# Third pair of score banks in the first attention chunk, an earlier k tile, and ratio copies on VectorE

## The diff under test

Four things. In chunk 0 (U < 128) the scores go to three pairs of banks in turn (0, 2 and 6) and run three slots ahead. The k tile of head 1 of sequence 0 is loaded at step 36 of the 66 of the q/k stage, and no longer behind the last steps of that stage. Its place in SBUF held the norm factors (`P_RS`) of the q/k stage, so for sequence 0 these move to a place inside the gate region at offset 69120. For heads of chunk 0 (H < 8) the ratio copy runs on VectorE, not ScalarE. The other eleven chunks keep their banks, loads and copies.

```diff
@@ -55,7 +55,7 @@
 P_YC, P_YS = 47104, 47616
 P_SQ = (87552, 49152)
 P_ROT = (26624, 30720)
-P_RS = (52736, 53760)
+P_RS = ((69120, 70144), (52736, 53760))
 Z_BANKS = (0, 1, 2, 4)
 
 B_S, B_O = 4, 5
@@ -82,6 +82,10 @@
             self.count[name] = self.count.get(name, 0) + by
             self.value[(kind,) + key] = (name, self.count[name])
         self.steps.append((kind, key, info))
+
+
+def score_bank(U):
+    return (0, 2, 6)[U % 3] if U < 128 else 2 * (U % 2)
 
 
 def ring_pieces(nseq):
@@ -385,7 +389,7 @@
         def scores(upto):
             while scored[0] <= upto:
                 U = scored[0]
-                put("score", U, b=2 * (U % 2))
+                put("score", U, b=score_bank(U))
                 scored[0] += 1
 
         def norm_tail(H):
@@ -423,7 +427,7 @@
         if more or s + 1 == nseq:
             at(base + D["gates"] + D["frc"], lambda: put("frc_in", g, sem="frc", by=16))
         at(base + D["gates"] - D["hc"], lambda: put("hc_in", g, sem="hc", by=16))
-        if qc == 0:
+        if qc == 0 and g > 0:
             at(base + 1, lambda: put("k_in", 8 * g + 1, sem="kd1", by=16))
         if more:
             at(base + 113, lambda: load_qk(8 * g + 8))
@@ -435,11 +439,12 @@
             at(base + nslot - D["xl"], lambda: [x_load(s + 1, t) for t in (2, 3, 4)])
             at(base + nslot - D["xt0"], lambda: a0_tr(s + 1, 0))
             at(base + nslot - D["xt1"], lambda: a0_tr(s + 1, 1))
-        scores(128 * g + 1)
+        lead = 3 if g == 0 else 2
+        scores(128 * g + lead - 1)
         credit = 0.0
         for i in range(nslot):
             if i < 128:
-                put("exp", 128 * g + i, b=2 * (i % 2))
+                put("exp", 128 * g + i, b=score_bank(128 * g + i))
             run_events()
             if i < D["gates"]:
                 if late and i % 11 == 0:
@@ -459,7 +464,7 @@
                     wdone((g, "g", t // 4), "gate", g, t)
             if i % 2 == 1:
                 if i + 2 < 128:
-                    scores(128 * g + i + 2)
+                    scores(128 * g + min(i + lead, 127))
                 if i % 16 == 1 and 16 < i <= 129:
                     for j in range(8):
                         put("sums", 8 * (8 * g + i // 16 - 1) + j)
@@ -677,6 +682,8 @@
                 load_qk(8 * g)
             if tau == 36:
                 put("q_in", 8 * g + 1, sem="qd1", by=16)
+                if s == 0:
+                    put("k_in", 1, sem="kd1", by=16)
             wpump()
             cur[0] += 1
         assert dft is None
@@ -1163,10 +1170,10 @@
                     if P >= 2:
                         act.wait_ge(*after("qm1", s, P - 2))
                         act.wait_ge(*after("qm2", s, P - 2))
-                    act.activation(out=ovf(P_RS[P % 2], 1024), in_=bank(3), func=AF.Ln, bias=epsc, scale=1.0)._wait_ge(*after("ss", s, P)).then_inc(S["qln"], 1)
+                    act.activation(out=ovf(P_RS[s > 0][P % 2], 1024), in_=bank(3), func=AF.Ln, bias=epsc, scale=1.0)._wait_ge(*after("ss", s, P)).then_inc(S["qln"], 1)
                 elif kind == "qexp":
                     s, P = key
-                    act.activation(out=ovf(P_RS[P % 2], 1024), in_=ovf(P_RS[P % 2], 1024), func=AF.Exp, scale=-0.5)._wait_ge(*after("qln", s, P)).then_inc(S["qexp"], 1)
+                    act.activation(out=ovf(P_RS[s > 0][P % 2], 1024), in_=ovf(P_RS[s > 0][P % 2], 1024), func=AF.Exp, scale=-0.5)._wait_ge(*after("qln", s, P)).then_inc(S["qexp"], 1)
                 elif kind == "exp":
                     U, = key
                     gp, u, b = U // 2, U % 2, a["b"]
@@ -1197,7 +1204,7 @@
                     if H > 1:
                         act.wait_ge(*after("oep", H - 2))
                     act.activation(out=ovf(O_EE[H % 2], 256), in_=ovf(O_L, 256), func=AF.Exp, bias=lneps, scale=2.0)._wait_ge(*after("cln", H)).then_inc(S["ceps"], 1)
-                elif kind == "ccp":
+                elif kind == "ccp" and key[0] >= 8:
                     H, = key
                     if H > 0:
                         act.wait_ge(*after("comb1", 8 * H - 1))
@@ -1322,7 +1329,7 @@
                     if P >= 4:
                         v.wait_ge(*after("qk_out", s, P - 4, 1))
                     v.wait_ge(*after("qsub", s, P))
-                    v.tensor_tensor(out=qk_store(P, 0), in0=rot(P, 0), in1=ovf(P_RS[P % 2], 1024), op=ALU.mult)._wait_ge(*after("qexp", s, P)).then_inc(S["qm1"], 1)
+                    v.tensor_tensor(out=qk_store(P, 0), in0=rot(P, 0), in1=ovf(P_RS[s > 0][P % 2], 1024), op=ALU.mult)._wait_ge(*after("qexp", s, P)).then_inc(S["qm1"], 1)
                 elif kind == "csub":
                     H, = key
                     if H > 0:
@@ -1334,6 +1341,11 @@
                         v.wait_ge(*after("cmm", H - 1))
                     v.scalar_tensor_tensor(out=ovb(O_CX, 512).rearrange("p (q c) -> p q c", q=4), in0=ovf(O_CE, 256).unsqueeze(1).to_broadcast([128, 4, 128]),
                                            scalar=neglam, in1=quad.unsqueeze(2).to_broadcast([128, 4, 128]), op0=ALU.mult, op1=ALU.mult)._wait_ge(*after("cexp", H)).then_inc(S["cx"], 1)
+                elif kind == "ccp" and key[0] < 8:
+                    H, = key
+                    if H > 0:
+                        v.wait_ge(*after("comb1", 8 * H - 1))
+                    v.tensor_copy(out=ovb(O_C, 512), in_=bank(B_S))._wait_ge(*after("cmm", H)).then_inc(S["ccp"], 1)
                 elif kind == "comb1":
                     gp, = key
                     lo = plo(gp)
@@ -1425,7 +1437,7 @@
                     if P >= 4:
                         pool.wait_ge(*after("qk_out", s, P - 4, 1))
                     pool.wait_ge(*after("qadd", s, P))
-                    pool.tensor_tensor(out=qk_store(P, 1), in0=rot(P, 1), in1=ovf(P_RS[P % 2], 1024), op=ALU.mult)._wait_ge(*after("qexp", s, P)).then_inc(S["qm2"], 1)
+                    pool.tensor_tensor(out=qk_store(P, 1), in0=rot(P, 1), in1=ovf(P_RS[s > 0][P % 2], 1024), op=ALU.mult)._wait_ge(*after("qexp", s, P)).then_inc(S["qm2"], 1)
                 elif kind == "osq":
                     H, = key
                     if H > 0:
@@ -1536,7 +1548,7 @@
                     sp.dma_start(out=ovb(O_QD[H % 2], 512), in_=q_d[h][:, (g % NTC) * 512:(g % NTC + 1) * 512]).then_inc(S["qd%d" % (H % 2)], 16)
                 elif kind == "k_in":
                     H, = key
-                    if H % 32 == 1:
+                    if H % 32 == 1 and H > 1:
                         sp.wait_ge(*after("qm1", H // 32, NP - 1))
                         sp.wait_ge(*after("qm2", H // 32, NP - 1))
                     sp.dma_start(out=ovb(O_KD[H % 2], 2048), in_=k_d[H % 8]).then_inc(S["kd%d" % (H % 2)], 16)
```

## What the kernel has to compute

```python
h = rmsnorm(x, g_mix)
q, k, v, f = split(h @ w_in)                  # 1024, 1024, 1024, 512 columns
q = rope(rmsnorm(q, g_q)); k = rope(rmsnorm(k, g_k))   # 16 maps of 64 columns
# 8 heads with two maps each, value of 128 columns
p = softmax(q k^T / 8)                        # for each map, 2048 x 2048
a = p[:, :, 0] - lam * p[:, :, 1]
o = rmsnorm(a @ v, g_sub)                     # per head
attn_out = o @ w_attn_br
four_out = real(fft2(f)) @ w_four_br
gates = sigmoid(h @ w_gate + b_gate)
x = x + (gates[0] * attn_out + gates[1] * four_out) @ w_out
y = x + square(relu(rmsnorm(x, g_mlp) @ w_up)) @ w_down
```

## The kernel as it stood

| what | before |
|---|---|
| median time | 4131.73 us (4130.54 to 4226.02, 3 runs) |
| the profiled execution | 4132.14 us, its span 4130.6 us on the slowest core |
| PE busy in the span | 3905.5 us (95%) |
| ScalarE (ACT) busy in the span | 2563.8 us (62%) |
| VectorE (DVE) busy in the span | 2413.7 us (58%) |
| 280 to 300 us: PE, ACT busy; DMA share | 6.70, 11.40 us of 20; 0.97 |
| 300 to 320 us: PE, ACT busy; DMA share | 6.72, 5.03 us of 20; 1.01 |
| 380 to 400 us: PE, ACT busy; DMA share | 14.00, 17.62 us of 20; 1.00 |
| 480 to 500 us: PE, ACT busy; DMA share | 19.22, 9.28 us of 20; 0.69 |

### One profiled run, no edit

The page is one execution under the profiler, slowest core; times in us unless marked ns, Lnnn a source line. Parts: engine busy times, 40 slices in busy tenths (PEclk is TensorE's granted clock), DMA queues, the critical chain, the costliest instruction groups (busy, mean ns, idle before and its releaser), DMA issues.

```text
span 4130.6 us, 71029 instructions; the slowest of 8 cores (4118.7 to 4130.6 us)
## 1 busy us (share of the span) xinstructions
PE 3905.5 (95%) x24732; PEld 1734.9 (42%) x25116; DVE 2413.7 (58%) x3831; ACT 2563.8 (62%) x3571; POOL 723.8 (18%) x855
## 2 busy tenths in 40 slices
PE   7976899999999999999999999999999999999999
PEld 3432344444444444444444444444444444444444
DVE  4755465564664686647556465478655655646552
ACT  4568766675765466657666576546666756657630
POOL 0761101011000381110000100048001010010100
PEclk9987999999999999999999999999999999999999
DMA  9899785535435534353453633643435344353353
GB/s 256 154 173 145 164 188 161 197 122 182 148 137 181 171 123 161 136 194 126 144 176 116 205 135 127 218 139 129 159 133 197 128 164 155 136 194 133 116 189 133
DMA packets 204395, 655.13 MB, mean 159 GB/s; under 512 B 16288, under 2 KB 111776, under 8 KB 158368
## 3 DMA queue, kind: packets, MB, share of 16 engines
q1 hardware_dynamic: 150192, 566.68, 40.8%
q0 software_dynamic: 53872, 83.89, 10.5%
HBM read 602.27 MB, written 115.34 MB: 174 GB/s over the span
## 4 chain that ended last, share of the span: by engine, by line
PE 84%; DVE 6%; ACT 4%; issue 3%; DMA 2%; POOL 1%; SPq 0%; another core or an unknown queue 0%; ACTq 0%; DVEq 0%; POOLq 0%
PE pall L1084 16%; PE pall L1072 14%; PE pall L965 9%; PE pall L1007 8%; PE pall L996 8%; PE pall L947 5%; PE pall L890 5%; PE pall L976 4%; PE pall L1018 4%; ACT sb_ov L1183 2%; PE pall L1038 2%; PE pall L1061 2%; PE pall L1029 2%; DVE sb_ov L1343 1%; DVE sb_ov L1347 1%
## 5 line engine op out<-in xcount | busy, mean ns | idle before, releaser
L1183 ACT ACTIVATE sb_ov<-pall 128x1024 bf16<-128x1024 f32 x1536 | 1505.1, 1020 | 640.8 <-PE pall L965 640.2
L1084 PE MATMUL pall<-sb_ov 128*128 128x512 bf16 x3033 | 716.2, 379 | 5.5 <-issue 5.2
L1072 PE MATMUL pall<-sb_ov 128*128 128x512 bf16 x2688 | 635.5, 379 | 11.4 <-DVE sb_ov L1393 9.0
L1343 DVE TENSOR_TENSOR sb_ov<-sb_ov 128x1024 bf16<-128x1024 bf16 x768 | 497.3, 688 | 161.5 <-ACT sb_ov L1204 161.5
L965 PE MATMUL pall<-sb_ov 64*128 64x512 bf16 x3072 | 497.6, 392 | 74.0 <-ACT sb_ov L1183 46.8
L1433 POOL TENSOR_TENSOR sb_ov<-sb_ov 128x512 bf16<-128x512 f32 x96 | 99.9, 1040 | 2604.3 <-DVE sb_ov L1354 2604.3
L1347 DVE TENSOR_TENSOR sb_ov<-sb_ov 128x1024 bf16<-128x1024 bf16 x768 | 498.2, 689 | 0.0
L1084 PEld LDWEIGHTS pall<-sb_ov 128*128 128x128 bf16 x3072 | 287.0, 98 | 387.6 <-issue 67.8
L996 PE MATMUL pall<-sb_ov 128*128 128x512 bf16 x1348 | 372.7, 395 | 28.1 <-issue 22.2
L1072 PEld LDWEIGHTS pall<-sb_ov 128*128 128x128 bf16 x2688 | 249.7, 98 | 345.5 <-issue 68.5
L947 PE MATMUL pall<-sb_ov 128*128 128x512 bf16 x1536 | 357.9, 379 | 0.0
(11 more groups left out here) (124 smaller groups left out, 4305.3 us busy)
## 6 DMA issues: line engine op xcount, KB each, us to landing
sb_ov<-wb_up SPq DMA_DIRECT2D x96, 1024.0 KB, 5.0
sb_ov<-wb_down SPq DMA_DIRECT2D x96, 1024.0 KB, 5.4
sb_ov<-k_s SPq DMA_DIRECT2D x96, 512.0 KB, 4.7
sb_ov<-wb_g SPq DMA_DIRECT2D x48, 1024.0 KB, 6.5
sb_ov<-v_s SPq DMA_DIRECT2D x96, 512.0 KB, 4.4
sb_ov<-x SPq DMA_DIRECT2D x48, 512.0 KB, 6.2
sb_ov<-wb_at SPq DMA_DIRECT2D x24, 1024.0 KB, 5.8
sb_ov<-x POOLq DMA_DIRECT2D x12, 2048.0 KB, 12.4
```

Of the source, the lines that this page charges most:

```text
L1072: r = pe.matmul(bank(b), lhsT=ovb(wlo + k * 512 + (f % 4) * 128, 128), rhs=hT(O_H2T)[:, :, k, :], start=k == 0, stop=k == 7)
L1084: r = pe.matmul(bank(b), lhsT=ovb(O_UT + f * 512 + tt * 128, 128), rhs=ovb(wlo + f8 * 512, 512), start=f == 0, stop=f == 31)
L1183: act.activation(out=ovb(lo, 2048).rearrange("p (m u c) -> p m u c", m=2, u=2)[:, :, u, :], in_=pall[:, b:b + 2, :], func=AF.Exp, scale=0. ...
L1343: v.tensor_tensor(out=two, in0=two, in1=ovb(O_C, 512).unsqueeze(1).to_broadcast([128, 2, 512]), op=ALU.mult).then_inc(S["comb1"], 1)
```

## Measured

The kernel needs nearly the same time, 0.26% less.

The changed kernel took 4123.59 us (median of 11 executions) beside 4132.82 us for the kernel before; the ratio is 0.9974, with a 95% interval of 0.9962 to 0.9985, so about 10.7 us were won where 26.7 were forecast. Several executions of every kernel were disturbed by a lower clock on one die; the ratios leave them out, the medians do not.

The account below looks back on a forecast made before the run. ScalarE was taken to pace chunk 0, TensorE to bound everything behind it. Gains of 14.5 + 14 + 4 less costs of 2 and 4 gave 26.5 us, so 4105 us, range 4094 to 4123.

Parts of the forecast that it names:

- within 2%: Whole kernel: the time changes by no more than 2% either way; chance 0.98.
- some 6 us come back as a wait for the v tile of head 0: Behind head 0: v lands at about 310, first needed about 303; a 6 us wait leaves 14.5 us won.
- the load's cost to the q/k stage: q/k stage before chunk 0: the extra k load meets equally full DMA engines, costing perhaps 2 us.
- The step that failed most: Behind chunk 0: everything is bound by TensorE, so the chunk's saving should move the end by as much.
- term of "perhaps 4 us" for DMA traffic: Shorter heads in chunk 0: k tiles late or converted weights missing behind the chunk, costing perhaps 4 us.
- 14 us from ScalarE's waits: Heads behind head 0: third bank pair removes nearly all 11.9 us on scores, part of 7.7 on sums.
- 4 from the copies: Chunk 0: eight ratio copies of 0.59 us leave ScalarE, gaining 4 us.
- the prediction's 17.5 us: Heads of chunk 0: each takes 17.5 us instead of 20.4.

## Looking back

### Why the prediction was wrong

The prediction said 4105 us, with 4094 to 4123 as the range. The kernel took 4123.59 us, and 0.9974 of the time before (interval 0.9962 to 0.9985). Its direction and its "within 2%" were right, its size was not: 10.7 us instead of 26.7. In short, the early k tile made most of the gain; about half of the shortfall is a wait for a load that the shorter chunk pushed behind a backlog in its queue, and most of the rest is that the heads became less fast than reckoned.

**The main cause of the gain** is the k tile of head 1, loaded in the q/k stage. It closes a hole of 20.7 us in ScalarE behind head 0. With that part alone the kernel took 0.9967 of the time before, 13.6 us less. The prediction's step, that some 6 us come back as a wait for the v tile of head 0, also held: ScalarE's hole was 7.72 us on the slowest core, and TensorE waited 3.6 to 8.0 us at the first matmuls with v on six of the cores. For the load's cost to the q/k stage the prediction took 2 us; in the five kernels that have it the first exponential came 0.1 to 1.4 us later.

**The step that failed most** is what happens behind the chunk. The prediction held everything there to be bound by TensorE, so that the chunk's saving reaches the end, less a term of "perhaps 4 us" for DMA traffic. The mechanism of that term was named, converted weights and tiles coming late because the same DMA traffic falls into less time, but it was mis-sized and its victims were not named. One is the residual tile x of chunk 0, a load of 2 MB in GpSimd's queue, behind the conversions of the MLP weights. These are issued per slot, so the shorter chunk issues them faster; the median landing of the `wb_up` conversions rose from 25.8 to 56.5 us, and the gap in which the DMA engines ran dry before the load of x is gone. On the slowest core x was issued 23 us earlier than before and landed at the same moment, 519 us, where it was now needed at 505. VectorE waited 14.2 us, TensorE 12.5 us. The granted clock was 0.84 from 508 to 514 us, with TensorE idle, and 0.50, the level of 1.2 GHz, from 514 to 523.9 us; the first eight matmuls behind the wait took 446 ns each, not 230. The other victim is the activation tile of the gates: TensorE waited for it on all eight cores, 3.6 us in the mean, and on none before.

With the load of x on SyncE's queue at the same place no core waited for it, and the kernel took 0.9955 of the time before, 18.6 us less. By these two ratios the wait is worth about 8 us of the time, twice the whole term, but their intervals overlap (0.9937 to 0.9972, and 0.9962 to 0.9985), so the 8 is an estimate. Loaded early, x left no wait either, and the kernel took 0.9966, only 3 us less than the changed kernel. The mean over the cores points the same way: 4100.7 us (SyncE's queue) and 4102.1 us (early) beside 4105.8 us, and the stretch from the gates to the MLP fell from 99.0 us to 93.0 and 93.4. In the kernel before, where nobody waits for x, loading it early brought nothing.

**The heads gained less than forecast.** For the heads behind head 0 the prediction took 14 us from ScalarE's waits and 4 from the copies. The gate region of the whole change starts 10.8 us ahead of that with the early k tile alone (433.2 and 444.0 us). Of the 14, the wait for scores gave 7.1 us (from 11.9 to 4.8), and the waits for sums, of which "part" was to go, rose from 7.7 to 8.9 us over the eight heads. The middle heads took 18.3 to 19.8 us on the slowest core, where they took 20.4 to 20.6; the prediction's 17.5 us did not follow from its own sum, by which 18 us over eight heads leave about 18.2. The third pair of banks alone moved the gate region by only 4.1 us and the time to 0.9989, as the gates' activation tile, issued a fixed number of slots ahead, then came 1.7 to 6.2 us late. With the ratio copies back on ScalarE the gate region started 2.4 us later, and the kernel took 0.9969, no more than the changed kernel, so no gain of the copies is seen in the time. In that execution x landed by 505 us and only one core waited for it, for 1.7 us.

**The metric is the slowest of eight cores.** The mean of the cores fell by 18.3 us, from 4124.1 to 4105.8, and the slowest by about 11. In the profiled executions the spans reached from 4118.7 to 4130.6 us before and from 4095.1 to 4117.2 after; the three cores with a long wait for x took 4117.2, 4116.4 and 4111.2 us, the five others 4095.1 to 4109.7. The order of the cores changes from one execution to the next. The prediction reckoned with one core's rows. The two parts that were run alone, 13.6 us for the k tile and 4.5 for the banks, add up to 18.1, beside 18.6 for the whole change without the wait for x; but the intervals of these ratios are 4 to 7 us either way and the copies are left out, so that they match so closely is luck.

What stays open: why x took 44.7 to 51.1 us in GpSimd's queue on three cores and 32.5 to 37.3 on the five others; how much of the effect of the other queue is the missing backlog and how much the kind of queue; and how much of the rest of the gap to the forecast is the late v tile and the late gates' tile on the slowest core, as no run moved those loads.

### What to carry to other kernels

When a stage with saturated DMA is made shorter, its background transfers do not get shorter: look behind the stage for the next load that stands in the same queue as the background work, and compare its landing time, not its issue time, with its new time of need. Look in the same way at loads that are issued a fixed number of steps ahead of their use. Put a load that somebody waits for in a queue without a backlog, or ahead of it. With several independent cores, sum up the terms for the core that has all the waits, since that one sets the time.

### What the runs showed of the hardware

A load of 2 MB, issued between 457 and 470 us with the DMA engines at a share near 1.0 (0.99 and 1.01 on core 0), took 32.5 to 51.1 us in GpSimd's queue behind weight conversions, and 15.3 to 20.8 us in SyncE's queue. The Trainium skill, "DMA: Bandwidth & Descriptors", section "Issuing engines are not separate DMA queues", says that starting DMAs from several engines only saves the time to issue them. For the amount moved nothing here speaks against it; for when one load lands, the measurement differs and decides: the choice of queue took away more than 15 us of landing time on seven of the eight cores, and with it the wait.
